# Attention probabilities transposed on VectorE and through GpSimd's DMAs instead of on TensorE, scatter rounds in pairs, and one copy two slots later, in a one-core decoder layer

## The chip, the cores and the metric

The kernel runs on one core of a Trainium2 chip. The metric is the device time of one execution in microseconds (us), the median of three runs. A profile of one further execution gives what each engine did.

## What is computed

One decoder layer for 256 tokens of width 4096, in float32. Cut to what matters here:

```python
def reference(x, ...):                      # x: (1, 256, 4096)
    xn = rmsnorm(h, norm_mix[l])
    h = h + token_mixing(xn, ...)           # w_in, four attention branches, gated merge, w_out
    h = h + peer_ffn(rmsnorm(h, norm_ffn[l]), ...)

# token_mixing: every softmax branch ends in a product of probabilities and values
    p = masked_softmax(s, valid)                          # b (DSA) and c (NSA, three parts), 4 heads
    o = jnp.einsum('btgrk,btkgd->btgrd', p, vg)
    num = jnp.einsum('bscij,bjcsd->bicsd', e, vb)         # d (dilated), 2 heads
    o = jnp.einsum('bhts,bshd->bthd', w, vb)              # a (stick-breaking), 4 heads
# peer_ffn: 128 expert weights per token scattered into a (256, 4096) matrix
    wmat = jnp.zeros(...).at[jnp.arange(B * S)[:, None], experts].add(coef)
    return wmat @ v
```

## The kernel before, in words

**The stream.** All large products take their weights from one stream of 680 chunks (slots). A chunk is 256 rows by 512 columns of a weight matrix. SyncE loads it into one of four ring places (`w_raw`), ScalarE rounds it to `w_hi` (line 1215), VectorE forms the rest `w_lo` (line 1641), and TensorE runs twelve matmuls of 512 columns: high by high (line 688), low by high (691), high by low (695). ScalarE may round chunk s once TensorE has ended chunk s-4, so ScalarE and VectorE run up to three chunks ahead of TensorE. Slots 0 to 175 are the input projection, 176 to 263 the merge of the branches, 264 to 391 the output projection, and then come the query, `peer_u` and `peer_v` products.

**Work between the chunks.** Each engine calls `between(s)` after its part of slot s, and tables of slot numbers at the top of the file say what is done there. So the order on every engine is written out by hand, and semaphores tie the engines together.

**The passes.** `PASSES` lists ten softmax passes: branch b for the two row tiles h = 0, 1 (passes 0 and 1); branch c, three parts per row tile (passes 2 to 7, of which 4 and 7 are the compressed part with 15 keys); branch d (8 and 9). With h = 1 there are two blocks of 128 keys. Pass i starts at slot `PASS_AT[i]`: TensorE makes the scores (`scores`, line 861), VectorE masks them at +3 (`mask_scores`), ScalarE takes exponentials at +4, VectorE normalises at +6 (`normalise`), TensorE transposes the probabilities at +5 (`turn_probs`, line 872; TensorE's +5 lies behind VectorE's +6), ScalarE copies them to `probs_t` at +8 (`copy_probs`), and TensorE multiplies them with the values at +7 (`weigh_values`, lines 884, 888, 894). The sum ends in a bank of PSUM called `side`, is split by `out_hi` and `out_lo` into `ot_*`, and is read by the merge.

**Moves through memory.** The normalised heads of branches c, d and a are already turned without TensorE (`BLOCKED`): VectorE transposes 32x32 blocks (`block_heads`, line 1728), GpSimd issues four DMAs that store the blocks and one that loads them back in another order (`move_heads`, lines 2501 and 2506), and ScalarE copies them to `feat_*` (`copy_heads`, line 1262). For branch a VectorE's part is in slot 182 and ScalarE's in slot 189. TensorE needs the result in slot 189 (`stick_z_scores`).

**Scatter.** From slot 495 on, 32 rounds build `wmat`. VectorE makes one-hot factors (`one_hots`), TensorE runs eight bf16 matmuls per round (`scatter`, line 974), ScalarE and VectorE add the result into `wmat` (`put_gates`, `add_gates`). Two rounds stand in every three slots, each in a slot of its own: round n is at slot 495 + 3n // 2.

Of the kernel before, what the change touches and what calls it, by code (L numbers as in the profile page):

```python
# [160 lines left out]
BLOCKED = {"c": (106, 113, 6, 1), "d": (147, 155, 8, 2), "a": (182, 189, 8, 1)}  # L161
# [13 lines left out]
PASS_AT = (75, 82, 115, 122, 129, 136, 143, 150, 161, 169)  # L175
# [18 lines left out]
ROUND_AT = {SCATTER_AT + n * 3 // 2: n for n in range(ROUNDS)}  # L194
PUT_END = max(ROUND_AT) + LEAD + 1
# [35 lines left out]

def build(nc, io):
# [32 lines left out]
    probs_t = at("probs_t", [P, 2, 4, P], F32, MG0 + 22 * KB)  # L265
    sel_mask = at("sel_mask", [P, NT, S], F32, MG0 + 26 * KB)
# [183 lines left out]
    probs_ready, probs_turned, probs_copied = sems("probs_ready", "probs_turned", "probs_copied")  # L450
    pv_done, out_hi_done, out_lo_done = sems("pv_done", "out_hi_done", "out_lo_done")
# [128 lines left out]
    with nc.Block() as block:  # L580
# [98 lines left out]
        def _(pe):  # L679
# [159 lines left out]
            def scores(i):  # L839
                br, h, part = PASSES[i]  # L840
                if i:
                    pe.wait_ge(probs_copied, i)
                else:
                    pe.wait_ge(index_read, 2)
                if br == "b":
                    pe.wait_ge(turned_copied, len(TURNS))
                else:
                    pe.wait_ge(head_copied, head_parts(br))
                f = feat[br]
                if br == "b":  # L850
# [12 lines left out]
                mm.then_inc(scores_ready, 1)  # L863
# [12 lines left out]
            def weigh_values(i):  # L876
                br, h, part = PASSES[i]
                pe.wait_ge(probs_copied, i + 1)
                if first_part(br, part):
                    done = sum(last_part(p[0], p[2]) for p in PASSES[:i])  # L880
                    if done:
                        pe.wait_ge(out_lo_done, done)
                if (br, part) == ("c", 0):
                    mm = pe.matmul(side[:, 3, :], v_cmp[:], probs_t[0:NCMP, 0, :, :], start=False, stop=True)
                elif br == "d":
                    for hs in range(2):
                        for s in range(h + 1):
                            mm = pe.matmul(side[:, 3, hs * P:(hs + 1) * P],
                                           proj[:, s, D_V + hs * HD:D_V + (hs + 1) * HD],
                                           probs_t[:, s, hs, :], start=(s == 0), stop=(s == h))  # L890
                else:
                    col = {("b", 0): B_V, ("c", 1): C_VS, ("c", 2): C_VW}[br, part]
                    for s in range(h + 1):
                        mm = pe.matmul(side[:, 3, :], proj[:, s, col:col + HD], probs_t[:, s, :, :],
                                       start=(s == 0 and first_part(br, part)), stop=(s == h and last_part(br, part)))
                mm.then_inc(pv_done, 1)

            def stick_z_scores(u):
                pe.wait_ge(head_copied, head_parts("a"))
                if u:  # L900
                    pe.wait_ge(stick_arg, 1)
                else:
                    pe.wait_ge(probs_copied, len(PASSES))
                    pe.wait_ge(out_lo_done, 6)
# [73 lines left out]
            def between(s):  # L978
# [34 lines left out]
                if s in ROUND_AT:  # L1013
                    scatter(ROUND_AT[s])
# [190 lines left out]
        def _(act):  # L1205
# [48 lines left out]
            def copy_heads(br):  # L1254
# [3 lines left out]
                for i in range(parts):  # L1258
                    act.wait_ge(head_moved, 16 * head_parts(br))
                    if br == "c":  # L1260
                        act.wait_ge(cmp_ready, 1)
                    nc.scalar.activation(
# [54 lines left out]
            def copy_probs(i):  # L1317
                br, h, part = PASSES[i]
                heads = 2 if br == "d" else 4
                act.wait_ge(probs_turned, i + 1)  # L1320
                if i:
                    act.wait_ge(pv_done, i)
                else:
                    act.wait_ge(cmp_split, 12)
                if (br, part) == ("c", 0):
                    e = nc.scalar.activation(flat(probs_t[0:NCMP, 0, :, :]), side[0:NCMP, 0, :], ACT.Copy)
                else:
                    for s in range(h + 1):
                        e = nc.scalar.activation(flat(probs_t[:, s, 0:heads, :]), side[:, s, 0:heads * P], ACT.Copy)
                e.then_inc(probs_copied, 1)  # L1330
# [160 lines left out]
            def between(s):  # L1491
# [31 lines left out]
                for i, at_slot in enumerate(PASS_AT):  # L1523
                    if s == at_slot + 4:
                        exponentials(i)
                    if s == at_slot + 8:
                        copy_probs(i)
                    if s == at_slot + 10 and last_part(PASSES[i][0], PASSES[i][2]):
# [41 lines left out]
                if s - LEAD - 1 in ROUND_AT:  # L1570
                    put_gates(ROUND_AT[s - LEAD - 1])
# [64 lines left out]
        def _(dve):  # L1636
# [12 lines left out]
            def norm_piece(br, i):  # L1649
# [8 lines left out]
                if i < 2:  # L1658
# [3 lines left out]
                    if n:  # L1662
                        dve.wait_ge(head_ms_done, n)
                    then(nc.vector.tensor_tensor(tmp, heads, heads, ALU.mult))
# [51 lines left out]
            def block_heads(br):  # L1716
# [3 lines left out]
                if br == "c":  # L1720
                    dve.wait_ge(scores_ready, 2)
                if br == "a":
# [65 lines left out]
            def mask_scores(i):  # L1788
# [5 lines left out]
                dve.wait_ge(scores_ready, i + 1)  # L1794
                if i:
                    dve.wait_ge(probs_turned, i)
# [22 lines left out]
            def normalise(i):  # L1819
# [20 lines left out]
                else:  # L1840
                    q = probs[:, 0:4, 0:nk]
                nc.vector.tensor_tensor(q, q, row_inv[:, 0:heads].unsqueeze(2).broadcast_to([P, heads, nk]), ALU.mult)\
                    .then_inc(probs_ready, 1)

# [324 lines left out]
            def between(s):  # L2169
# [30 lines left out]
                for i, at_slot in enumerate(PASS_AT):  # L2200
# [4 lines left out]
                    if s == at_slot + 11 and last_part(PASSES[i][0], PASSES[i][2]):  # L2205
# [34 lines left out]
                if s - 1 in ROUND_AT:  # L2240
                    one_hots(ROUND_AT[s - 1])
                if s - LEAD - 1 in ROUND_AT:
                    add_gates(ROUND_AT[s - LEAD - 1])
# [227 lines left out]
        def _(pool):  # L2471
# [36 lines left out]

            pool.wait_ge(half_ready, 1)
# [130 lines left out]
```

## Time and profile before

| what | value |
| --- | --- |
| median of 3 runs | 1904.04 us (1901.73 to 1905.06) |
| the profiled execution | 1902.91 us, its span 1901.1 us |
| TensorE matmuls busy | 1895.0 us (100%) |
| VectorE, ScalarE, GpSimd busy | 1469.0, 985.1, 47.2 us |
| share of TensorE in the chain that ended last | 98% |
| granted TensorE clock | 1.000 |
| mean DMA rate | 220 GB/s |

The span runs from the first to the last instruction; the execution's own time is 1.8 us longer. A matmul's duration in the trace overlaps with those around it: what a matmul costs is the distance to the next start. A number in square brackets behind a row is the idle time of the engine just before it, and who ended it.

### The profile page before, as it was taken

What the parts mean: (1) busy time and instruction counts of PE and PEld (TensorE: products, weight loads), DVE (VectorE), ACT (ScalarE), POOL (GpSimd) and SP (SyncE); (2) the same over time, 40 slices, a digit from 0 to 9 for tenths busy, and PEclk for the clock granted to TensorE, in tenths of its full rate; (3) what the DMA queues carried; (4) which work ended last, traced back from release to release, by engine and by line L of the source; (5) the groups of instructions that cost most, each with busy time, mean ns of one, the idle gap of its engine ahead of it and who ended that gap; (6) DMA issues with size and microseconds to landing.
All of it is one profiled execution on the core that took longest, in us unless ns stands there. A gap on an engine that the chain in (4) does not pass through costs nothing.

```text
span 1901.1 us, 25767 instructions
## 1 busy us (share of the span) xinstructions
PE 1895.0 (100%) x8897; PEld 1562.4 (82%) x8897; DVE 1469.0 (77%) x2147; ACT 985.1 (52%) x1207; POOL 47.2 (2%) x69
## 2 busy tenths in 40 slices
PE   9999999999999999999999999999999999999999
PEld 8888888878878888888888888888887788888887
DVE  7578775684566889889765555899988878999897
ACT  7654644444556555546454464444444455555553
POOL 0010010000000000000000000000000000000000
DMA  9986667656565669877887776777766668666664
GB/s 329 337 233 167 167 176 238 175 162 215 173 223 176 188 189 290 272 234 231 260 256 234 216 225 218 233 210 219 218 205 194 196 207 290 221 215 224 214 222 155
DMA packets 200369, 418.46 MB, mean 220 GB/s; under 512 B 46112, under 2 KB 124576, under 8 KB 199488
## 3 DMA queue, kind: packets, MB, share of 16 engines
q1 hardware_dynamic: 174048, 369.35, 62.9%
q10 hardware_dynamic: 20976, 25.19, 4.0%
q0 software_dynamic: 5232, 22.42, 3.3%
q8 instruction: 71, 1.16, 0.2%
q14 instruction: 42, 0.34, 0.1%
HBM read 393.03 MB, written 23.86 MB: 219 GB/s over the span
## 4 chain that ended last, share of the span: by engine, by line
PE 98%; DMA 1%; DVE 0%; issue 0%; ACT 0%; POOL 0%; SPq 0%; ACTq 0%; DVEq 0%; POOLq 0%
PE acc L688 25%; PE acc L691 25%; PE acc L695 25%; PE acc L736 2%; PE acc L738 2%; PE acc L742 2%; PE acc L1168 2%; PE side L1046 1%; PE side L1048 1%; PE side L1047 1%; PE acc L1174 1%; PE acc L1088 1%; PE acc L1087 1%; PE acc L1093 1%; PE side L861 1%; PE side L974 1%
## 5 line engine op out<-in xcount | busy, mean ns | idle before, releaser
L1641 DVE TENSOR_TENSOR w_lo<-w_raw,w_hi 128x1024 fp32r<-128x1024 f32 (+1 forms) x649 | 784.8, 1213 | 381.5 <-ACT w_hi L1215 376.7
L1215 ACT ACTIVATE w_hi<-w_raw 128x1024 fp32r<-128x1024 f32 (+1 forms) x649 | 680.7, 1052 | 701.6 <-PE acc L695 570.8
L688 PE MATMUL acc<-w_hi,xt_hi 128*128 128x512 f32 x1348 | 365.1, 393 | 0.0
L691 PE MATMUL acc<-w_hi,xt_lo 128*128 128x512 f32 x1348 | 360.7, 389 | 0.0
L695 PE MATMUL acc<-w_lo,xt_hi 128*128 128x512 f32 x1348 | 360.5, 389 | 0.0
L691 PEld LDWEIGHTS acc<-w_hi,xt_lo 128*128 128x128 f32 x1348 | 253.1, 188 | 53.2
L695 PEld LDWEIGHTS acc<-w_lo,xt_hi 128*128 128x128 f32 x1348 | 253.1, 188 | 53.0
L688 PEld LDWEIGHTS acc<-w_hi,xt_hi 128*128 128x128 f32 x1348 | 250.6, 188 | 51.9 <-issue 1.8
L688 PE MATMUL acc<-w_hi,x_hi 128*128 128x512 f32 x640 | 175.1, 395 | 0.0
L691 PE MATMUL acc<-w_hi,x_lo 128*128 128x512 f32 x640 | 171.5, 390 | 0.0
L695 PE MATMUL acc<-w_lo,x_hi 128*128 128x512 f32 x640 | 171.4, 390 | 0.0
L695 PEld LDWEIGHTS acc<-w_lo,x_hi 128*128 128x128 f32 x640 | 120.2, 188 | 25.7
L691 PEld LDWEIGHTS acc<-w_hi,x_lo 128*128 128x128 f32 x640 | 120.1, 188 | 25.7
L688 PEld LDWEIGHTS acc<-w_hi,x_hi 128*128 128x128 f32 x640 | 117.2, 188 | 22.2
L1585 ACT ACTIVATE t_hi<-t_raw 128x1024 fp32r<-128x1024 f32 x46 | 47.5, 1057 | 24.3 <-PE acc L1048 16.6
L1371 ACT ACTIVATE gate<-acc 128x512 f32<-128x512 f32 x64 | 34.7, 595 | 39.1 <-PE acc L695 39.1
L2330 DVE TENSOR_TENSOR t_lo<-t_raw,t_hi 128x1024 fp32r<-128x1024 f32 x46 | 54.1, 1217 | 0.0
L688 PE MATMUL acc<-w_hi,zt_hi 128*128 128x512 f32 x128 | 34.4, 391 | 0.0
L691 PE MATMUL acc<-w_hi,zt_lo 128*128 128x512 f32 x128 | 34.2, 389 | 0.0
L695 PE MATMUL acc<-w_lo,zt_hi 128*128 128x512 f32 x128 | 34.2, 389 | 0.0
L1903 DVE TENSOR_TENSOR gate<-acc,gate 128x512 f32<-128x512 f32 x48 | 30.7, 681 | 0.0
L1313 ACT ACTIVATE probs<-probs,small 128x128 f32<-128x128 f32 (+2 forms) x44 | 18.3, 417 | 23.3 <-DVE small L1816 23.2
(385 smaller groups left out, 2064.9 us busy)
## 6 DMA issues: line engine op xcount, KB each, us to landing
w_raw<-in_stream SPq DMA_DIRECT2D x504, 512.0 KB, 4.2
w_raw<-in_w_in SPq DMA_DIRECT2D x16, 496.0 KB, 4.0
w_raw<-in_w_in SPq DMA_DIRECT2D x16, 480.0 KB, 4.5
w_raw<-in_w_in SPq DMA_DIRECT2D x16, 464.0 KB, 3.8
w_raw<-in_w_in SPq DMA_DIRECT2D x16, 448.0 KB, 4.0
w_raw<-in_w_in SPq DMA_DIRECT2D x16, 432.0 KB, 3.8
w_raw<-in_w_in SPq DMA_DIRECT2D x16, 416.0 KB, 4.0
w_raw<-in_w_in SPq DMA_DIRECT2D x16, 400.0 KB, 3.7
```

The source lines that it names most:

```text
L688: pe.matmul(o[h], lhs(k0 + j, h)[0], wh[j], start=first and j == 0, stop=False)
L691: pe.matmul(o[h], lhs(k0 + j, h)[1], wh[j], start=False, stop=False)
L695: mm = pe.matmul(o[h], lhs(k0 + j, h)[0], wl[j], start=False, stop=last and j == 1)
L736: pe.matmul(o, lhs(k0 + j, h)[0], wh[j], start=first and j == 0, stop=False)
L738: pe.matmul(o, lhs(k0 + j, h)[1], wh[j], start=False, stop=False)
L742: mm = pe.matmul(o, lhs(k0 + j, h)[0], wl[j], start=False, stop=last and j == 1)
L1168: pe.matmul(o, xt(2 * kp + j, h)[p], w[0][j], start=kp == 1 and h == 1 and p == 0 and j == 0, stop=False)
L1215: nc.scalar.activation(w_hi[:, slot, 0:width], w_raw[:, slot, 0:width], ACT.Copy).then_inc(hi_ready, 1)
L1371: e = nc.scalar.activation(gate[:, n % 2, h, :], acc[:, 1, h, :], ACT.Sigmoid)
L1585: nc.scalar.activation(flat(hi_tile[:, d]), flat(raw[:, d]), ACT.Copy).then_inc(t_hi_done, 1)
L1641: nc.vector.tensor_tensor(w_lo[:, slot, 0:width], w_raw[:, slot, 0:width], w_hi[:, slot, 0:width].bitcast(F32), ALU.subtract).then_inc(lo_ ...
L2330: nc.vector.tensor_tensor(flat(lo_tile[:, d]), flat(raw[:, d]), flat(hi_tile[:, d]).bitcast(F32), ALU.subtract).then_inc(t_lo_done, 1)
```

## The change

1. The probabilities of eight passes (all but 4 and 7) are no longer transposed on TensorE and copied by ScalarE. VectorE transposes them in 32x32 blocks right behind `normalise` (`block_probs`), GpSimd stores the blocks with four DMAs and loads them with one (`move_probs`), and `weigh_values` reads `probs_in` with a rearranged view, in pieces of 32 elements. The product comes at +10 instead of +7, `out_hi` at +13 and `out_lo` at +14.
2. Passes start six slots apart instead of seven in branches c and d; the head moves of branch d come one slot later. `scores` waits for the maxima of the pass before rather than for its copy.
3. The scatter rounds 2m and 2m+1 both come at slot 495 + 3m.
4. ScalarE's copy of branch a's heads is in slot 191 instead of 189.

```diff
-BLOCKED = {"c": (106, 113, 6, 1), "d": (147, 155, 8, 2), "a": (182, 189, 8, 1)}
+BLOCKED = {"c": (106, 113, 6, 1), "d": (148, 156, 8, 2), "a": (182, 191, 8, 1)}
...
-PASS_AT = (75, 82, 115, 122, 129, 136, 143, 150, 161, 169)
+PASS_AT = (75, 82, 115, 121, 127, 133, 139, 145, 159, 165)
+BY_BLOCK = [i for i, (b, _, part) in enumerate(PASSES) if (b, part) != ("c", 0)]
...
-ROUND_AT = {SCATTER_AT + n * 3 // 2: n for n in range(ROUNDS)}
+ROUND_AT = {SCATTER_AT + 3 * m: (2 * m, 2 * m + 1) for m in range(ROUNDS // 2)}
...
             def scores(i):
                 br, h, part = PASSES[i]
                 if i:
-                    pe.wait_ge(probs_copied, i)
+                    pe.wait_ge(row_max_ready, i)
                 else:
                     pe.wait_ge(index_read, 2)
+                if turned_before(i):
+                    pe.wait_ge(probs_copied, turned_before(i))
...
             def weigh_values(i):
                 br, h, part = PASSES[i]
-                pe.wait_ge(probs_copied, i + 1)
+                if i in BY_BLOCK:
+                    pe.wait_ge(probs_moved, 16 * (blocked_before(i) + 1))
+                else:
+                    pe.wait_ge(probs_copied, turned_before(i) + 1)
...
-                        mm = pe.matmul(side[:, 3, :], proj[:, s, col:col + HD], probs_t[:, s, :, :],
+                        mm = pe.matmul(side[:, 3, :], proj[:, s, col:col + HD],
+                                       probs_in[i][:, :, s].rearrange("p a r t -> p r a t"),
...
-                    if s == at_slot + 5:
+                    if s == at_slot + 5 and i not in BY_BLOCK:
                         turn_probs(i)
-                    if s == at_slot + 7:
+                    if s == at_slot + (10 if i in BY_BLOCK else 7):
                         weigh_values(i)
...
-                if s in ROUND_AT:
-                    scatter(ROUND_AT[s])
+                for n in ROUND_AT.get(s, ()):
+                    scatter(n)
...
+            def block_probs(i):
+
+                br, h, _ = PASSES[i]
+                nk, n = (h + 1) * P, blocked_before(i)
+                q = probs_of[h][:].rearrange("p (s g) k -> p s g k", g=3)[:, :, 0, :] if br == "d" else \
+                    probs_of[h][:, 0:4, 0:nk]
+                dve.wait_ge(probs_ready, i + 1)
+                if n:
+                    dve.wait_ge(probs_stored, 64 * n)
...
+                for s in range(h + 1):
+                    e = nc.vector.transpose(probs_blk[i][:, :, s].rearrange("p b r t -> p r b t"),
+                                            q[:, :, s * P:(s + 1) * P].rearrange("p r (b j) -> p r b j", j=32))
+                e.then_inc(probs_blocked, 1)
...
-                if s - 1 in ROUND_AT:
-                    one_hots(ROUND_AT[s - 1])
-                if s - LEAD - 1 in ROUND_AT:
-                    add_gates(ROUND_AT[s - LEAD - 1])
+                for i in range(2):
+                    if s - i in ROUND_AT:
+                        one_hots(ROUND_AT[s - i][i])
+                    if s - LEAD - 1 - i in ROUND_AT:
+                        add_gates(ROUND_AT[s - LEAD - 1 - i][i])
...
+            def move_probs(i):
+
+                n = blocked_before(i)
+                pool.wait_ge(probs_blocked, n + 1)
+                for a in range(4):
+                    pool.dma_start(probs_d[n][:, :, a, 0:probs_cols(i)].rearrange("b j x -> j b x"),
+                                   probs_blk[i][32 * a:32 * a + 32].rearrange("j b s r t -> j b (s r t)"))\
+                        .then_inc(probs_stored, 16)
+                pool.wait_ge(probs_stored, 64 * (n + 1))
+                if i:
+                    pool.wait_ge(pv_done, i)
+                else:
+                    pool.wait_ge(cmp_split, 12)
+                pool.dma_start(probs_in[i][:].rearrange("p a s r t -> p a (s r t)"),
+                               probs_d[n][:, :, :, 0:probs_cols(i)].rearrange("b j a x -> (b j) a x"))\
+                    .then_inc(probs_moved, 16)
...
             branch_rstd("b")
+            move_probs(0)
+            move_probs(1)
             branch_rstd("c")
...
             move_heads("c")
+            move_probs(2)
+            move_probs(3)
             branch_rstd("d")
+            move_probs(5)
+            move_probs(6)
             move_heads("d")
+            move_probs(8)
+            move_probs(9)
```

On TensorE the first scatter rounds stood like this before (a row is one group of matmuls; `x4` and `x8` count them):

```order
L695 MATMUL acc<-w_lo,x_hi 128x512 x4
L974 MATMUL side<-hot_q,hot_c_170 128x96 x8
L688 MATMUL acc<-w_hi,x_hi 128x512 x4
L691 MATMUL acc<-w_hi,x_lo 128x512 x4
L695 MATMUL acc<-w_lo,x_hi 128x512 x4
L974 MATMUL side<-hot_q,hot_c_171 128x96 x8
L688 MATMUL acc<-w_hi,x_hi 128x512 x4
```

and stand like this now:

```order
L714 MATMUL acc<-w_lo,x_hi 128x512 x4
L999 MATMUL side<-hot_q,hot_c_186 128x96 x8
L999 MATMUL side<-hot_q,hot_c_187 128x96 x8
L707 MATMUL acc<-w_hi,x_hi 128x512 x4
L710 MATMUL acc<-w_hi,x_lo 128x512 x4
```

Two rounds now share one interruption of the stream; lines 707, 710 and 714 are the former 688, 691 and 695.

On GpSimd's queue, between the rsqrt pieces (`small`) of branch d and branch d's head moves, nothing stood before:

```order
L2477 TENSOR_TENSOR small<-small 128x8
L2501 DMA head_blocks_d<-head_blk_d_94 32x4x256 x4
L2501 DMA head_blocks_d<-head_blk_d_95 32x4x256 x4
L2506 DMA head_in_d_96<-head_blocks_d 128x1024
```

and now passes 5 and 6 stand there, and passes 8 and 9 behind the head moves:

```order
L2522 TENSOR_TENSOR small<-small 128x8
L2564 DMA probs_blocks<-probs_blk_68 32x4x256 x4
L2572 DMA probs_in_76<-probs_blocks 128x1024
L2564 DMA probs_blocks<-probs_blk_69 32x4x256 x4
L2572 DMA probs_in_77<-probs_blocks 128x1024
L2546 DMA head_blocks_d<-head_blk_d_110 32x4x256 x4
L2546 DMA head_blocks_d<-head_blk_d_111 32x4x256 x4
L2551 DMA head_in_d_112<-head_blocks_d 128x1024
```

Each load stands behind the four stores of its own pass, and all of it in one queue.

## Rows read from the trace of the kernel before

**Rows 1.** The page: busy us of each engine, share of the span, instructions

```profile
PE 1895.0 (100%) x8897; PEld 1562.4 (82%) x8897; DVE 1469.0 (77%) x2147; ACT 985.1 (52%) x1207; POOL 47.2 (2%) x69
```

**Rows 2.** Waits of TensorE, longest first: total us, times, longest

```profile
PE acc L736 <- DVE rows L1903: 2.1, 1, 2.1
```

**Rows 3.** Chain that ended last, 335 to 352 us (pass 2): start, us, what

```profile
341.01 0.44 PE side L872 x4
...
344.20 0.91 PE acc L688 x4
...
346.92 0.86 PE side L894 x2
```

**Rows 4.** Timeline of TensorE, 404 to 418 us (pass 5): start, us, what

```profile
405.99 1.03 PE L872 MATMUL side<-ident,probs 128*128 128x128 f32 x8
...
409.63 1.07 PE L688 MATMUL acc<-w_hi,xt_hi 128*128 128x512 f32 x4
```

**Rows 5.** Groups of TensorE instructions by form: count, busy us, mean ns

```profile
L894 PE MATMUL side<-probs_t,proj 128*128 128x512 f32 x18 | 8.7, 592 | 0.0
L872 PE MATMUL side<-ident,probs 128*128 128x128 f32 x42 | 5.9, 272 | 0.0
...
L888 PE MATMUL side<-probs_t,proj 128*128 128x128 f32 x12 | 1.7, 274 | 0.0
```

**Rows 6.** Timeline, 1396 to 1412 us: the first two scatter rounds

```profile
1398.52 0.37 PEld L974 LDWEIGHTS side<-hot_q,hot_c 128*128 128x128 bf16 x8 [0.26 <-issue]
1398.52 0.51 PE L974 MATMUL side<-hot_q,hot_c 128*128 128x96 bf16 x8
...
1398.86 1.17 PE L688 MATMUL acc<-w_hi,x_hi 128*128 128x512 f32 x4
...
1401.71 0.51 PE L974 MATMUL side<-hot_q,hot_c 128*128 128x96 bf16 x8
```

**Rows 7.** Timeline of all engines, 536 to 558 us: branch a's heads

```profile
547.59 1.92 ACT L1262 ACTIVATE feat_a<-head_in_a 128x2048 f32<-128x2048 f32 x1 [3.37 <-DMA head_in_a<-head_blocks_a]
...
549.25 1.07 PE L695 MATMUL acc<-w_lo,zt_hi 128*128 128x512 f32 x4
...
552.46 0.71 PE L736 MATMUL acc<-w_hi,ot_b_hi 128*128 128x512 f32 x2 [2.14 <-DVE rows L1903]
```

**Rows 8.** DMA issues by tile: count, KB each, median us to landing

```profile
head_blocks_d<-head_blk_d POOLq DMA_DIRECT2D x8, 128.0 KB, 3.8
head_in_d<-head_blocks_d POOLq DMA_DIRECT2D x2, 512.0 KB, 5.6
head_blocks_a<-head_blk_a POOLq DMA_DIRECT2D x4, 256.0 KB, 6.4
head_in_a<-head_blocks_a POOLq DMA_DIRECT2D x1, 1024.0 KB, 7.5
```

**Rows 9.** Timeline of GpSimd, 200 to 560 us: issuing branch d's DMAs

```profile
421.65 4.43 POOL L2501 DMA_DIRECT2D head_blocks_d<-head_blk_d  x8 [41.18 <-DVE head_blk_d L1728]
```

**Rows 10.** Timeline of VectorE, 380 to 445 us: blocks of heads, and normalising pass 6

```profile
419.77 2.48 DVE L1728 STREAM_TRANSPOSE head_blk_d<-proj 128x512 f32<-128x512 f32 x4
422.18 2.32 DVE L1641 TENSOR_TENSOR w_lo<-w_raw,w_hi 128x1024 fp32r<-128x1024 f32 x2
...
425.02 1.23 DVE L1842 TENSOR_TENSOR probs<-probs,small 128x1024 f32<-128x1024 f32 x1
```

**Rows 11.** Stretch 400:420: length, busy PE, PEld, DVE, ACT, POOL, clock, DMA share, GB/s

```profile
400.00:420.00 20.00, 20.00 (x91) 16.02 (x90) 16.98 (x20) 8.66 (x14) 0.00 (x0) 1.00 0.59 168
```

**Rows 12.** Timeline of VectorE, 1384 to 1425 us: an add of a round; idle time

```profile
1402.41 0.42 DVE L2147 TENSOR_TENSOR wmat<-side,wmat 128x256 f32<-128x256 f32 x1
...
1408.96 1.23 DVE L1641 TENSOR_TENSOR w_lo<-w_raw,w_hi 128x1024 fp32r<-128x1024 f32 x1 [1.22 <-ACT w_hi L1215]
```

**Rows 13.** ScalarE's copy of branch d's heads, in 32-element pieces (min/median/max ns)

```profile
L1262 ACT ACTIVATE feat_d<-head_in_d x2: 1041/1042/1044, 442.4 to 443.3; 128x1024 f32<-128x1024 f32 x2
```

**Rows 14.** The page's costliest groups: ScalarE's rounding of a chunk, contiguous

```profile
L1215 ACT ACTIVATE w_hi<-w_raw 128x1024 fp32r<-128x1024 f32 (+1 forms) x649 | 680.7, 1052 | 701.6 <-PE acc L695 570.8
```

More of the change, by code:

```diff
@@ L229, in last_part, with blocked_before, turned_before @@
     return br != "c" or part == 0
+def blocked_before(i):
+    return sum(n < i for n in BY_BLOCK)
+def turned_before(i):
+    return i - blocked_before(i)
 def build(nc, io):
@@ L265, in build, with probs_tile @@
     probs_t = at("probs_t", [P, 2, 4, P], F32, MG0 + 22 * KB)
+    probs_d = nc.dram_tensor("probs_blocks", (len(BY_BLOCK), 4, 32, 4, NT * 128), F32, kind="Internal").ap()
+    def probs_tile(i, name, to):
+        br, h, _ = PASSES[i]
+        return at(f"{name}{i}", [P, 4, h + 1, 2 if br == "d" else 4, 32], F32, to)
+    probs_blk = {i: probs_tile(i, "probs_blk", MG0 + {"b": 8 if i else 28, "c": 12, "d": 0}[PASSES[i][0]] * KB) for i in BY_BLOCK}
+    probs_in = {i: probs_tile(i, "probs_in", MG0 + 22 * KB) for i in BY_BLOCK}
     sel_mask = at("sel_mask", [P, NT, S], F32, MG0 + 26 * KB)
@@ L889, in weigh_values @@
                                            proj[:, s, D_V + hs * HD:D_V + (hs + 1) * HD],
-                                           probs_t[:, s, hs, :], start=(s == 0), stop=(s == h))
+                                           probs_in[i][:, :, s, hs, :], start=(s == 0), stop=(s == h))
                 else:
@@ L902, in stick_z_scores @@
                 else:
-                    pe.wait_ge(probs_copied, len(PASSES))
+                    pe.wait_ge(row_max_ready, len(PASSES))
                     pe.wait_ge(out_lo_done, 6)
@@ L1261, in copy_heads @@
                         act.wait_ge(cmp_ready, 1)
+                    if br == "d":
+                        act.wait_ge(probs_stored, 64 * blocked_before(8))
                     nc.scalar.activation(
@@ L1317, in copy_probs @@
             def copy_probs(i):
[L1318 to L1330, printed above, removed]
+                act.wait_ge(probs_turned, turned_before(i) + 1)
+                act.wait_ge(pv_done, i)
+                nc.scalar.activation(flat(probs_t[0:NCMP, 0, :, :]), side[0:NCMP, 0, :], ACT.Copy)\
+                    .then_inc(probs_copied, 1)
             def out_hi(i):
@@ L1525, in between @@
                         exponentials(i)
-                    if s == at_slot + 8:
+                    if s == at_slot + 8 and i not in BY_BLOCK:
                         copy_probs(i)
-                    if s == at_slot + 10 and last_part(PASSES[i][0], PASSES[i][2]):
+                    if s == at_slot + (13 if i in BY_BLOCK else 10) and last_part(PASSES[i][0], PASSES[i][2]):
                         out_hi(i)
@@ L1663, in norm_piece @@
                         dve.wait_ge(head_ms_done, n)
+                    if br == "c":
+                        dve.wait_ge(probs_stored, 64)
                     then(nc.vector.tensor_tensor(tmp, heads, heads, ALU.mult))
@@ L1721, in block_heads @@
                     dve.wait_ge(scores_ready, 2)
+                    dve.wait_ge(probs_stored, 128)
                 if br == "a":
@@ L1794, in mask_scores @@
                 dve.wait_ge(scores_ready, i + 1)
+                if turned_before(i):
+                    dve.wait_ge(probs_turned, turned_before(i))
                 if i:
-                    dve.wait_ge(probs_turned, i)
+                    dve.wait_ge(probs_blocked, blocked_before(i))
                 if br == "d":
@@ L2204, in between @@
                         normalise(i)
-                    if s == at_slot + 11 and last_part(PASSES[i][0], PASSES[i][2]):
+                        if i in BY_BLOCK:
+                            block_probs(i)
+                    if s == at_slot + (14 if i in BY_BLOCK else 11) and last_part(PASSES[i][0], PASSES[i][2]):
                         out_lo(i)
@@ L2239, in between @@
                     copy_picks()
-                if s - 1 in ROUND_AT:
-                    one_hots(ROUND_AT[s - 1])
-                if s - LEAD - 1 in ROUND_AT:
-                    add_gates(ROUND_AT[s - LEAD - 1])
+                for i in range(2):
+                    if s - i in ROUND_AT:
+                        one_hots(ROUND_AT[s - i][i])
+                    if s - LEAD - 1 - i in ROUND_AT:
+                        add_gates(ROUND_AT[s - LEAD - 1 - i][i])
                 if s in WEIGH_AT:
@@ L2507, in move_heads, with probs_cols @@
                                    head_d[br][i].rearrange("b j a x -> (b j) (a x)")).then_inc(head_moved, 16)
+            def probs_cols(i):
+                br, h, _ = PASSES[i]
+                return (h + 1) * (2 if br == "d" else 4) * 32
+            def move_probs(i):
[13 more added lines that the diff above has]
+                    .then_inc(probs_moved, 16)
             pool.wait_ge(half_ready, 1)
```

10 lines of the change are left out of this document (8 added, 2 removed).

## The prediction

> **What bounds the kernel now.** I read the page first: TensorE's matmuls are busy for 1895.0 us of a span of 1901.1 [rows 1]. The reader is to see that only what TensorE executes, or waits for, can change the time. Then its waits: it stands for another engine once after the start, 2.1 us in the merge [rows 2]. Everything else is the cost of its own instructions, and for that durations mislead, since matmuls overlap; starts have to be compared. In the chain [rows 3] a chunk of the stream without work between takes 346.92 - 344.20 = 2.72 us. What an interruption costs is the distance between two chunks less that. The granted clock was 1.00, the higher of the two levels, 2.4 GHz, also in the middle of the passes [rows 11].
>
> The sum is made against the profiled execution: 1902.91 us, of which 1.8 lie outside the span. The median of the three runs, 1904.04, is 1.1 above it.
>
> **Transposes leave TensorE.** Four of them, pass 2: from 341.01 to 344.20 is 3.19, less a chunk 0.47 us [rows 3]. Eight, pass 5: from 405.99 to 409.63 is 3.64, less a chunk 0.92 [rows 4]. So one costs (0.92 - 0.47) / 4 = 0.11 us, and the interruption 0.02. The change removes 4, 8, 4, 4, 8, 8, 2 and 4, which are the 42 of line 872 with 128 keys [rows 5]: 42 x 0.1125 + 8 x 0.02 = 4.9 us, all of it on the path.
> The same row gives 272 ns as the duration of one [rows 5]; 42 of these would be 11.4 us. I take the starts, because the eight of pass 5 fill 0.92 us and not 2.2. "TensorE: Matmul & The Clock Gate", Part 4, of the Trainium skill says that a PE-mode transpose takes about 275 ns in a kernel, mostly latency; this trace agrees with the duration but shows that the latency overlaps, so by the page the term would be 11.4, by the rows 4.9.
>
> **The products move from +7 to +10.** Their number and shape stay (18 and 12 matmuls [rows 5]). Before, six products stood in the slot of the next pass's scores and shared its interruption; now none does: 6 x 0.02, 0.1 us lost. Each now reads its moving operand in pieces of 32 elements instead of 512 in a row. No row shows TensorE doing that. From one side it costs nothing: ScalarE reads `head_in` in 32-element pieces in 1042 ns for 1024 elements [rows 13], against 1052 for a contiguous chunk [rows 14]. From the other, a matmul of line 894 stands for 0.43 us (0.86 for two [rows 3]), and twice that is 18 x 0.43 + 12 x 0.11 = 9.1 us more. I take nothing, as rows 13 is nearest; a gain has no reason.
>
> **Scatter in pairs.** Before, round follows round after 1401.71 - 1398.52 = 3.19 us, so one costs 0.47, and its eight matmuls take 1398.86 - 1398.52 = 0.34 of that [rows 6]. The rest, 0.13, is the switch from and to the stream, and 16 of 32 switches go: 2.1 us. Bounds: nothing, if the second round waits for its add; and 16 x 0.26 = 4.2, if all the idle time that weight loading shows before a round [rows 6] counts.
>
> **The copy of branch a's heads, two slots later.** ScalarE waited 3.37 us for the load, then copied for 1.92; TensorE had started the last third of a chunk at 549.25, could have gone on at 549.25 + 2.72 / 3 = 550.16, and went on at 552.46 [rows 7]. That is a stall of 2.3 us. Two slots are 5.4 us, more than the wait of 3.37, so ScalarE rounds chunks meanwhile and finds the data there. TensorE needs the copy after slot 189, which ends 550.16 + 2.72 = 552.9; copying from 547.59 + 2.0 at the latest ends at 551.5. The stall goes whole: 2.3 us. Late next would be the scores of branch a, with 1.4 us to spare.
>
> **What has to stay hidden.** VectorE gets 10.5 transposes of 128x512 at 0.62 (2.48 for four [rows 10]), 6.5 us in all, and ScalarE loses its copies. In its fullest stretch VectorE is busy 16.98 of 20 us [rows 11]; a pass with two blocks adds 1.24 per 17 us or so, and the denser passes about 0.6, so some 18.9 of 20. It runs up to three chunks ahead and can be about 5 us late before TensorE sees it. I count nothing; without this cover each us would be a us.
>
> DMAs: a pass issues five on GpSimd's queue. Four issues take 4 x 0.55 = 2.2 us (4.43 for eight [rows 9]), the stores land after 3.8 to 6.4, the load after 5.6 to 7.5 [rows 8]: 11.6 to 16.1 us. The room: VectorE is in slot +6 when TensorE begins chunk +3; rounding 1.05 [rows 14], `w_lo` 1.2, normalising 1.23 and small pieces, blocks 1.24 [rows 10] take about two chunks; TensorE comes to the product after chunk +10. That leaves six chunks, 16.3 us, and up to 3 more where scores and products of the neighbours lie between. Passes 5 and 6 meet norm pieces on VectorE, so there some 3 us go. The sizes are like branch d's (512 KB) or less, so I take the lower end, and no stall. GpSimd's other duties (rsqrt for c and d, the head moves) wait behind these in its queue; each is wanted several slots later. Added traffic is 5.5 MB in some 300 us, 18 GB/s beside 168 [rows 11]; a weight load has more than a chunk of slack.
>
> **Sum:** 4.9 - 0.1 + 2.1 + 2.3 = 9.2 us less. 1902.91 - 9.2 = 1893.7 for the profiled execution, 1894.8 as a median.
>
> **Rivals.**
> *TensorE waits for some loads.* With the upper end, 16.1, and VectorE 3 us late, passes 5 and 6 stall some 2 us each and two or three others 0.5: 3 to 6 us back, 1898 to 1901. For it: in the merge just such a load was late [rows 7]. Against it: those were 1024 KB, here 256 or 512. Chance 0.17.
> *Part of the smaller terms fails.* The second round of a pair needs the add of the round two before. VectorE makes it in slot 495 + 3m + 2, when TensorE begins chunk 3m - 1; rounding 1.05, `w_lo` 1.23 and two adds of 0.42 [rows 12] are 3.1 us, and TensorE needs it two chunks and eight matmuls later, at 5.8. One us of lateness from the slot before is usual, and a transpose of 1.2 falls there three times: just enough. VectorE has 1.2 us idle in three slots [rows 12]. If the pairs give nothing, or the copy still comes late, the time is 1897. Also the case that the change doesn't do all it says. Chance 0.11.
> *The transposes cost what their duration says.* The gain is 15.7, the time 1888. Chance 0.04: rows 4 speak against it.
> *TensorE reads pieces slowly.* At twice the time the gain is gone, 1904. Chance 0.04.
> *Slower: GpSimd's issues wait for VectorE.* If each of the five issues of a pass first waits out a VectorE instruction of 1.23 us, the chain grows by 6.2 to 17.8 - 22.3 us, in the middle 20; less 16.3 that is a stall of 3.7 in each of eight passes, 30 less 9.2: 1925. It is slower from 17.5 us on (stalls of 9.2 / 8 = 1.2). Against it: eight issues took 4.43 us, 0.55 each, while VectorE ran one `w_lo` behind the other from 422.18 [rows 9, 10]. "SBUF — State Buffer", "SBUF: two separate sides", of the Trainium skill states such a rule: GpSimd can't write descriptors while a VectorE instruction holds the shared port. By that rule the change would lose time; the issues here don't show it. Chance 0.03.
>
> **How the numbers follow.** The forecast holds with 0.61: 1892 to 1897. About 0.2% or 3.8 us is what a measurement of this kernel can tell from no change. Faster by more than that: 0.61 + 0.11 + 0.04 and 0.12 of the first rival, 0.88. Within: 0.05 of the first rival and 0.03 of slow pieces, 0.08. Slower: 0.03 and 0.01, 0.04. The range goes from 1891.5, the upper bound of the pairs and a run at the lower edge of the spread, to 1900, most of the stalls.
>
> **What would show it.** TensorE has 42 transposes fewer, and its starts around a product show no gap; the row of waits shows no wait for `probs_in`. If it does, the DMA chain was longer than the room. Products keep 592 ns; above that, pieces cost. Two rounds start 0.34 apart, and the pair costs 0.81. No idle time stands before line 736's successor near 550 us. GpSimd's issues stay at 0.55. The sum is wrong if the span moves by other than 9 us while these hold.

## The result, and the profile after

The changed kernel takes 1893.71 us, median of five runs (1893.58 to 1895.71). Beside it the kernel before took 1905.06 (five runs, 1901.73 to 1905.19). The ratio is 0.9948, with a 95% interval of 0.9938 to 0.9959: some 10 us less, between 7.8 and 11.8 (the two medians themselves are 11.4 apart). The forecast was 1894.8. In this document every ratio with its interval is against the kernel before.

The profiled executions give a finer comparison, 1902.91 and 1893.71 us. Their spans went from 1901.1 to 1891.9, 9.2 less. The page of the changed kernel, against [rows 1]:

```profile
span 1891.9 us, 25741 instructions
...
PE 1887.2 (100%) x8855; PEld 1560.3 (82%) x8855; DVE 1477.8 (78%) x2159; ACT 979.1 (52%) x1195; POOL 72.1 (4%) x109
```

TensorE has 42 matmuls fewer and is still the bound. VectorE gained 8.8 us of work, GpSimd 25 us, and ScalarE lost 6. None of that shows in the span. The waits of TensorE, longest first (total us, times, longest), against [rows 2]:

```profile
PE side L741 <- DVE warm L2453: 1.3, 1, 1.3
PE acc L726 <- ACT w_hi L1240: 0.7, 1, 0.7
```

Both lie at the start of the kernel. No product waits for `probs_in`, and line 755 (736 before) waits for nobody in the merge. The groups of TensorE by line and shape (busy us, mean ns), against [rows 5]:

```profile
L999 PE MATMUL side<-hot_q,hot_c 128*128 128x96 bf16 x256 | 13.7, 207 | 0.0
...
L918 PE MATMUL side<-probs_in,proj 128*128 128x512 f32 x18 | 8.7, 592 | 0.0
L912 PE MATMUL side<-probs_in,proj 128*128 128x128 f32 x12 | 1.7, 274 | 0.0
```

The products read 32-element pieces in the 592 and 274 ns that they took for contiguous rows. The last two lines stand where 894 and 888 stood. Starts say the same: from the first matmul of pass 1's product to the last third of the chunk behind it is 254.89 - 251.33 = 3.56 us before and 262.92 - 259.36 = 3.56 after.

How much room the loads left is read from GpSimd's timeline (start, us, what, idle time before it) and from the DMA issues (count, KB each, median us to landing), against [rows 8, 9]:

```profile
416.75 2.19 POOL L2564 DMA_DIRECT2D probs_blocks<-probs_blk  x4 [13.43 <-DVE probs_blk L1883]
422.60 0.56 POOL L2572 DMA_DIRECT2D probs_in<-probs_blocks  x1 [3.66 <-DMA probs_blocks<-probs_blk]
```

```profile
probs_blocks<-probs_blk POOLq DMA_DIRECT2D x12, 128.0 KB, 3.0
probs_in<-probs_blocks POOLq DMA_DIRECT2D x3, 512.0 KB, 5.3
```

This is pass 6. GpSimd waits 3.66 us for its stores to land, and the load, issued at 422.60, is there 5.2 us later (the median of the three of its size is 5.3), at 427.8. From the timeline of TensorE, the product that wants it, and the chunks around it:

```profile
428.94 1.07 PE L714 MATMUL acc<-w_lo,xt_hi 128*128 128x512 f32 x4
429.85 1.88 PE L918 MATMUL side<-probs_in,proj 128*128 128x512 f32 x4
431.17 1.49 PE L707 MATMUL acc<-w_hi,xt_hi 128*128 128x512 f32 x4
```

Some 2 us were left, behind a chain of 11.1 (416.75 to 427.8). The same reading for all eight, from the landing of the load to the start of the product, in us:

| pass | 0 | 1 | 2 | 3 | 5 | 6 | 8 | 9 |
| --- | --- | --- | --- | --- | --- | --- | --- | --- |
| chain | 10.8 | 11.2 | 9.7 | 9.5 | 11.8 | 11.1 | 10.3 | 11.1 |
| left | 7.4 | 6.5 | 8.1 | 9.3 | 2.0 | 2.1 | 8.7 | 2.5 |

The full stretch of [rows 11]:

```profile
400.00:420.00 20.00, 20.00 (x90) 15.99 (x89) 17.65 (x22) 9.25 (x16) 2.76 (x5) 1.00 0.76 215
```

VectorE is busy 17.65 of 20 us there; 18.9 was expected. But this isn't its fullest stretch in either kernel. Of the stretches of 20 us taken every 2 us from 370 to 450, the fullest of the kernel before and of the changed one are these:

```profile
394.00:414.00 20.00, 20.00 (x90) 16.02 (x89) 18.37 (x22) 10.59 (x18) 0.00 (x0) 1.00 0.58 160
```

```profile
388.00:408.00 20.00, 20.00 (x90) 16.67 (x89) 19.21 (x23) 6.67 (x11) 2.82 (x5) 1.00 0.70 203
```

So VectorE went from 18.37 to 19.21 of 20 us there. The four issues of pass 6 take 0.55 us each, as before. A pair of scatter rounds, from the chain that ended last, against [rows 6]:

```profile
1390.49 0.91 PE acc L714 x4
1391.40 0.70 PE side L999 x16
1392.09 0.99 PE acc L707 x4
1393.09 0.92 PE acc L710 x4
1394.01 0.92 PE acc L714 x4
1394.93 0.91 PE acc L707 x4
```

1394.93 - 1391.40 = 3.53, less a chunk of 2.72, is 0.81 for a pair; two single rounds cost 0.94.

To split the 9.2 us I subtract starts on TensorE in the timelines: the passes (from the indexer's scores, the first that write `side` from `idx_t`, to the first chunk of the merge), the merge (from there to the scores of branch a), and the stretch from the first scatter round to a fixed product behind the last round. In us:

| kernel | passes | merge | scatter |
| --- | --- | --- | --- |
| before | 341.08 | 41.41 | 223.69 |
| changed | 337.08 | 38.39 | 221.66 |

One product, 0.91 us, moved from the merge's stretch into the passes', so the first two columns are read as a sum: 382.49 and 375.47, 7.0 less. The scatter gives 2.0, the rest 0.15.

### The profile page after: what moved, and what is told of

It reads as the page before. It is cut to its first block, busy times and chain, and to the rows that moved or that the text cites. A ratio compares the mean times of both kernels' runs of the same rounds, so it can differ in the third digit from the quotient of the medians.

```text
span 1891.9 us, 25741 instructions
## 1 busy us (share of the span) xinstructions
PE 1887.2 (100%) x8855; PEld 1560.3 (82%) x8855; DVE 1477.8 (78%) x2159; ACT 979.1 (52%) x1195; POOL 72.1 (4%) x109
## 4 chain that ended last, share of the span: by engine, by line
PE 100%; DMA 0%; ACT 0%; DVE 0%; SPq 0%; issue 0%
PE acc L707 26%; PE acc L710 25%; PE acc L714 25%; PE acc L755 3%; PE acc L757 3%; PE acc L761 3%; PE acc L1193 2%; PE side L1072 1%; PE side L1071 1%; PE side L1073 1%; PE acc L1199 1%; PE acc L1113 1%; PE acc L1112 1%; PE acc L1118 1%; PE side L882 1%; PE side L999 1%
## 5 line engine op out<-in xcount | busy, mean ns | idle before, releaser
L707 PE MATMUL acc<-w_hi,zt_hi 128*128 128x512 f32 x128 | 34.5, 392 | 0.0
```

The source lines that it names most:

```text
L707: pe.matmul(o[h], lhs(k0 + j, h)[0], wh[j], start=first and j == 0, stop=False)
```

## The experiments

The runs below came in two sets, and the last three each by itself. In the first the kernel before took 1903.09 us (27 runs, 1901.17 to 1905.93), in the second 1903.41 (18 runs, 1901.8 to 1906.52). Its first five runs, at 1905.06, were on the high side.

### The pairs alone (pairs_only)

The kernel before with the scatter rounds two by two.

```diff
-ROUND_AT = {SCATTER_AT + n * 3 // 2: n for n in range(ROUNDS)}
-PUT_END = max(ROUND_AT) + LEAD + 1
+ROUND_AT = {SCATTER_AT + 3 * m: (2 * m, 2 * m + 1) for m in range(ROUNDS // 2)}
+PUT_END = max(ROUND_AT) + LEAD + 2
```

> The kernel before with the scatter rounds in pairs and nothing else. Theory (a switch between the stream and bf16 matmuls costs 0.13 us on TensorE, and 16 of 32 go): 2.0 to 2.1 us less, all of it between the first and the last round. Rival (the second round of a pair waits for VectorE's add): less than 1 us less, and TensorE shows a wait before line 974's successor.

Measured: 1901.6 us (11 runs), ratio 0.9991 (0.9982 to 1.0). The scatter stretch is 221.66, 2.03 less, as in the changed kernel. But the span grew to 1902.2, because the merge took 43.75 instead of 41.41. The timeline of TensorE there:

```profile
549.76 1.07 PE L695 MATMUL acc<-w_lo,zt_hi 128*128 128x512 f32 x4
553.72 1.02 PE L736 MATMUL acc<-w_hi,ot_b_hi 128*128 128x512 f32 x2 [2.88 <-DVE rows L1904]
554.53 1.06 PE L738 MATMUL acc<-w_hi,ot_b_lo 128*128 128x512 f32 x2
555.39 1.06 PE L742 MATMUL acc<-w_lo,ot_b_hi 128*128 128x512 f32 x2
```

and the stretches around it (columns as in [rows 11]):

```profile
550.00:555.00 5.00, 2.12 (x8) 1.40 (x7) 3.11 (x4) 4.57 (x6) 0.00 (x0) 0.89 0.20 52
555.00:560.00 5.00, 5.00 (x21) 4.18 (x20) 1.68 (x2) 0.37 (x1) 0.00 (x0) 0.77 0.72 252
```

The edit touches nothing before 1388 us, so this is the stall of [rows 7] in another size: 2.88 us idle instead of 2.14, and behind it pairs of matmuls 0.85 apart where they stood 0.45 to 0.54 apart in the kernel before. The granted clock was 0.89 and 0.77 in these stretches, part of the time at the lower level, 1.2 GHz. The pairs' term is confirmed in its own stretch; the medians alone, 1.5 us apart with an interval of 0 to 3.4, wouldn't do it. It also follows that a span alone can't tell the terms apart.

### The later copy alone (copy_only)

```diff
-BLOCKED = {"c": (106, 113, 6, 1), "d": (147, 155, 8, 2), "a": (182, 189, 8, 1)}
+BLOCKED = {"c": (106, 113, 6, 1), "d": (147, 155, 8, 2), "a": (182, 191, 8, 1)}
```

> The kernel before with ScalarE's copy of branch a's heads in slot 191 instead of 189. Theory (ScalarE stood in its queue for the DMA and held back the rounding of two chunks): 2.3 us less, and no wait of TensorE at line 736 any more. Rival (the wait moves to the scores of branch a, which need the copy after slot 189): about 0.

Measured: 1900.81 us (11 runs), ratio 0.9986 (0.9977 to 0.9995), span 1898.6. The merge takes 39.01, 2.40 less, and line 736 waits for nothing. Alone, the later copy does what the prediction says; the rival, a wait moved to branch a's scores, isn't there.

### The passes alone (blocks_only)

The changed kernel with the old scatter rounds and the copy at slot 189.

```diff
-BLOCKED = {"c": (106, 113, 6, 1), "d": (148, 156, 8, 2), "a": (182, 191, 8, 1)}
+BLOCKED = {"c": (106, 113, 6, 1), "d": (148, 156, 8, 2), "a": (182, 189, 8, 1)}
...
-ROUND_AT = {SCATTER_AT + 3 * m: (2 * m, 2 * m + 1) for m in range(ROUNDS // 2)}
+ROUND_AT = {SCATTER_AT + n * 3 // 2: n for n in range(ROUNDS)}
```

> The changed kernel with the scatter rounds and the copy as before: only the probabilities go through VectorE's blocks and GpSimd's DMAs. Theory (TensorE loses 42 transposes at 0.11 us and waits for nothing new): 4.8 us less than before, and the 2.3 us wait at the merge is still there. Rival (the head start of the copy mattered, or part of the gain was the order of the passes): less than 3 or more than 6.

Measured: 1896.65 us (5 runs), ratio 0.9963 (0.9949 to 0.9977). That is 6.4 less than before and not 4.8, so the rival's condition (more than 6) is met by the medians, though the interval, 4.4 to 9.7, doesn't exclude 4.8. The stretches are clearer: passes and merge sum to 375.46, as in the changed kernel. TensorE's only wait at line 755 in this execution is this:

```profile
PE acc L755 <- ACT w_hi L1240: 0.2, 1, 0.2
```

It lies at 754 us, some 200 us behind the scores of branch a, and has nothing to do with the stall; between 500 and 560 us TensorE waits for nobody. With the copy back at its old slot the stall didn't come back. In ScalarE's timeline the copy stands right behind the rounding:

```profile
538.89 1.06 ACT L1240 ACTIVATE w_hi<-w_raw 128x1024 fp32r<-128x1024 f32 x1
539.84 1.92 ACT L1289 ACTIVATE feat_a<-head_in_a 128x2048 f32<-128x2048 f32 x1
```

In the kernel before it had waited 3.37 us for the load [rows 7]. So the stall went with the passes, too. A wait of 0.7 us at line 1071 (at 806 us), which this execution has and the changed kernel's has not, lies outside these stretches.

### The copy at its old slot, all else changed (copy_189)

```diff
-BLOCKED = {"c": (106, 113, 6, 1), "d": (148, 156, 8, 2), "a": (182, 191, 8, 1)}
+BLOCKED = {"c": (106, 113, 6, 1), "d": (148, 156, 8, 2), "a": (182, 189, 8, 1)}
```

> The changed kernel with only the copy of branch a's heads back in slot 189. Theory A, formed on blocks_only (where the wait at the merge was 0.2 us though the copy stood in slot 189): with the last pass out of the way the heads of branch a are turned 1.7 us earlier against TensorE, so the stall is already gone by that, and this kernel takes the same time as the changed one within 1 us. Theory B, of the prediction (only the later copy takes the stall away): 2.3 us more than the changed kernel.

Measured: 1894.55 us (5 runs; ratio 0.995, 0.9936 to 0.9963). Passes 337.08, merge 38.54: 0.15 above the changed kernel. In this kernel ScalarE waits 1.1 us for the load, and TensorE's waits show none at line 755. Once the passes are moved, the later copy is worth 0.15 us here and nothing in blocks_only, whose merge takes 38.38. Theory A held, though the 0.2 us that it starts from is the wait at 754 us and no remainder of the stall.

### The old kernel with branch d's last passes two slots earlier (early_d)

```diff
-PASS_AT = (75, 82, 115, 122, 129, 136, 143, 150, 161, 169)
+PASS_AT = (75, 82, 115, 122, 129, 136, 143, 150, 159, 167)
```

> The kernel before with passes 8 and 9 (branch d) starting in slots 159 and 167 instead of 161 and 169, nothing else. Theory A (the last pass's product in slot 176 and its split hold ScalarE and VectorE back just before branch a's heads are turned): the wait of TensorE at line 736 falls from 2 or 3 us to under 1, and the time by 1.5 to 2.4. Theory B (only the place of the copy counts, or the DMAs' own duration): no difference.

Measured: 1901.08 us (11 runs), ratio 0.9987 (0.9978 to 0.9996), no wait at line 736. Passes and merge sum to 380.12, against 382.49 before and 380.08 with the later copy alone. The edit takes no transpose from TensorE and leaves the copy of branch a's heads in slot 189; the place of the last passes suffices. VectorE's timeline shows why. In the kernel before, at the start of the merge:

```profile
521.44 1.23 DVE L1641 TENSOR_TENSOR w_lo<-w_raw,w_hi 128x1024 fp32r<-128x1024 f32 x1 [4.99 <-ACT w_hi L1215]
522.58 0.42 DVE L1849 TENSOR_TENSOR ot_d_lo<-side,ot_d_hi 128x256 fp32r<-128x256 f32 x1
...
526.62 2.37 DVE L1728 STREAM_TRANSPOSE head_blk_a<-proj 128x1024 f32<-128x1024 f32 x2
```

and with the passes earlier:

```profile
515.04 0.42 DVE L1849 TENSOR_TENSOR ot_d_lo<-side,ot_d_hi 128x256 fp32r<-128x256 f32 x1
...
520.94 2.36 DVE L1641 TENSOR_TENSOR w_lo<-w_raw,w_hi 128x1024 fp32r<-128x1024 f32 x2 [3.27 <-ACT w_hi L1215]
...
525.78 2.36 DVE L1728 STREAM_TRANSPOSE head_blk_a<-proj 128x1024 f32<-128x1024 f32 x2
```

VectorE stood idle 4.99 us for a rounded chunk before, and 3.27 with the passes earlier. ScalarE was late with the chunk because the split of branch d's last product stood there ahead of a table load and a gate, as its timeline of the kernel before shows:

```profile
517.68 0.38 ACT L1335 ACTIVATE ot_d_hi<-side 128x256 fp32r<-128x256 f32 x1 [1.34 <-PE side L888]
518.08 1.28 ACT L1371 ACT_TABLE_LOAD   x1
519.37 1.09 ACT L1371 ACTIVATE gate<-acc 128x512 f32<-128x512 f32 x2
520.34 2.01 ACT L1215 ACTIVATE w_hi<-w_raw 128x1024 fp32r<-128x1024 f32 x2
```

Waiting for that product (1.34 us) and splitting it (0.38) make the 1.7 us by which the two idle times differ. With the passes earlier the split lies ahead of this place, while the table load and the gate stay.

Branch a's heads were then cut into blocks 12.75 us after the merge's first chunk (526.62 - 513.87); with the passes earlier it is 10.7 (525.78 - 515.09), in the changed kernel 11.0. GpSimd's wait for their stores was also shorter with the passes earlier, 6.77 us instead of 8.26, for a reason that no run shows. Both together brought the issue of the load from 26.2 to 22.6 us after the merge's first chunk, and the copy no longer waited for it.

### The transposes twice (turns_twice)

The 42 transposes of the kernel before are issued twice, into the same place.

```diff
-                for s in range(2 if nk > P else 1):
+                for _, s in [(t, s) for t in range(1 if part == 0 and br == "c" else 2) for s in range(2 if nk > P else 1)]:
```

> The kernel before with each of the 42 transposes with 128 keys issued twice into the same place. By the distance of starts (0.1125 us each): 4.7 us more than before. By the duration in the trace (272 ns each): 11.4 us more.

Measured: 1907.19 us (11 runs), ratio 1.002 (1.0011 to 1.0029). The passes' stretch grew by 345.54 - 341.08 = 4.46, or 0.106 each. By starts 0.1125 was expected, by durations 0.272. The group of these matmuls:

```profile
L872 PE MATMUL side<-ident,probs 128*128 128x128 f32 x84 | 10.5, 272 | 0.0
```

The mean stays 272 ns while the price is 0.106 us: the durations overlap.

### The product two slots earlier (plus8)

The changed kernel with each product at +8 instead of +10, and what reads it as much earlier.

```diff
-                    if s == at_slot + (10 if i in BY_BLOCK else 7):
+                    if s == at_slot + (8 if i in BY_BLOCK else 7):
```

> The changed kernel with the products of the eight passes two slots earlier, at +8 instead of +10 (their split too). Theory (a chain of stores and load of 11 to 12 us, as the changed kernel's trace shows: loads of passes 5, 6 and 9 land 2 to 3 us before their product): TensorE waits at the products of passes 5, 6 and 9, together 6 to 9 us more. Rival (the move is far shorter than its room and would be hidden anyway): 0.

Measured: 1910.69 us (5 runs), ratio 1.0033 (1.002 to 1.0047), 17 us above the changed kernel's median, and a passes' stretch of 352.28, 15.2 more. The expected 6 to 9 us were too few. The waits of TensorE:

```profile
PE side L918 <- DMA probs_in<-probs_blocks: 7.1, 2, 4.3
PE side L912 <- DMA probs_in<-probs_blocks: 3.0, 1, 3.0
```

These are passes 1 (2.77 us), 5 (4.32) and 9 (2.98), 10.1 in all. Two of the three places were expected. Taking away two slots, 5.4 us, turned the 2.0 us of pass 5 and the 2.5 of pass 9 into waits, so the room was as thin there as the timelines say. Pass 6 didn't wait, since TensorE came to its product later by the stall of pass 5 (at 434.96, its load had landed at 428.9). Pass 1 did, though it had 6.5 us left: with the products their splits moved, too, and ScalarE now stood for pass 0's product ahead of pass 1's exponentials:

```profile
233.98 0.60 ACT L1353 ACTIVATE ot_b_hi<-side 128x512 fp32r<-128x512 f32 x1 [5.03 <-PE side L918]
```

VectorE cut pass 1's blocks 3.15 us later for it (at 243.27 instead of 240.12). So the edit doesn't vary the room alone. Most of the other 5 us stands behind the waits. The timeline of TensorE at pass 5, and the two stretches (columns as in [rows 11]):

```profile
413.18 3.78 PE L918 MATMUL side<-probs_in,proj 128*128 128x512 f32 x4 [4.32 <-DMA probs_in<-probs_blocks]
415.98 2.69 PE L707 MATMUL acc<-w_hi,xt_hi 128*128 128x512 f32 x4
418.47 1.20 PE L710 MATMUL acc<-w_hi,xt_lo 128*128 128x512 f32 x4
419.50 1.07 PE L714 MATMUL acc<-w_lo,xt_hi 128*128 128x512 f32 x4
```

```profile
410.00:415.00 5.00, 1.82 (x2) 0.84 (x3) 3.04 (x4) 3.91 (x10) 0.00 (x0) 0.69 0.73 231
415.00:420.00 5.00, 5.00 (x14) 3.29 (x13) 4.60 (x8) 0.00 (x0) 0.00 (x0) 0.63 0.66 162
```

A product and two thirds of a chunk took 419.50 - 413.18 = 6.32 us; for pass 6 in the same run it was 438.52 - 434.96 = 3.56. The granted clock was 0.69 and 0.63 here. Pass 9 shows the same in a smaller size (2.98 us idle, 1.7 more behind it). A wait of 4.32 us thus cost 7.1.

### The block transposes three times (blocks_thrice)

VectorE issues every block transpose of the changed kernel three times.

```diff
-                for s in range(h + 1):
+                for n, s in [(n, s) for n in range(3) for s in range(h + 1)]:
+                    if n and s == 0:
+                        then(e)
```

> The changed kernel with VectorE's block transposes of the probabilities done three times over, 13 us more work for VectorE. Theory (VectorE runs up to three chunks ahead and the work is covered; only the products of passes 5, 6 and 9, whose loads land 2 to 3 us early, can feel 2.5 us more): 0 to 2 us more. Rival (VectorE is already at its limit in the stretch of the passes): 5 us more or above.

Measured: 1898.58 us (6 runs), ratio 0.9968 (0.9956 to 0.998), 4.9 above the changed kernel's median; the passes' stretch grew by 3.3. Here neither theory had the number. The waits of TensorE:

```profile
PE acc L714 <- DVE w_lo L1660: 2.8, 4, 1.3
```

Three of the four lie at passes 5 and 6 (410.81, 423.35, 427.0), at most 1.26 us each and 2.3 together; the fourth, 0.5 us, is at 792 us, far behind the passes. They are for the rest `w_lo` of the weights, not for a product, so the theory's way of stalling was wrong as well. Thus 2.7 us more of VectorE per pass of two blocks is just too much there, and in the other passes it is hidden.

### Both kernels again (before_again1, before_again2, after_again)

The two kernels without an edit, one execution each.

> The kernel before, unchanged, one more profile. Theory (the load of branch a's heads lands at a different moment in every execution, and a wait of TensorE near 3 us is followed by some us at a granted clock below 1.00): the wait at line 736 lies anywhere from 1 to 4 us, the stretch from the merge's first chunk to branch a's scores from 39 to 44 us, above 42 only with a clock below 1.00 there. Rival (the stall is the same 2.3 us in every execution and the spread comes from elsewhere): 41.4 us again.

> As the run before it: the wait at line 736 from 1 to 4 us by the theory, 2.1 by the rival.

> The changed kernel, unchanged, one more profile. Theory: no wait at the merge, the stretch from the merge's first chunk to branch a's scores is 38.4 us again, and the passes' stretch 337.1. Rival (its times spread for the same reason as those before): a wait at the merge or at a product.

Measured: 1902.87, 1902.46 and 1894.6 us. The waits of the first and of the second:

```profile
PE acc L736 <- DVE rows L1903: 1.2, 1, 1.2
```

```profile
PE acc L736 <- DVE rows L1903: 1.4, 1, 1.4
```

| kernel | passes | merge |
| --- | --- | --- |
| before_again1 | 341.07 | 40.46 |
| before_again2 | 341.07 | 40.68 |
| after_again | 337.08 | 38.38 |

The waits of 1.2 and 1.4 us and the stretches of 40.46 and 40.68 lie in the theory's ranges and not at the rival's 2.1 and 41.4. What varies can be read from five executions in which the copy stands in slot 189 behind late passes. The load's issue and landing are counted from the merge's first chunk, in us:

| execution | load issued | time to land | landed | idle time at line 736 |
| --- | --- | --- | --- | --- |
| before_again1 | 26.3 | 6.5 | 32.8 | 1.17 |
| turns_twice | 25.0 | 7.9 | 32.9 | 1.31 |
| before_again2 | 26.3 | 6.6 | 32.9 | 1.39 |
| before | 26.2 | 7.5 | 33.7 | 2.14 |
| pairs_only | 26.1 | 8.4 | 34.5 | 2.88 |

In each the idle time is the landing less 31.5 or 31.6 us. Where the load landed earlier than that, at 29.2 (early_d), 29.5 (blocks_only) and 30.8 (copy_189), TensorE had no idle time there. So the landing of this load sets the stall.

The stall of the kernel before is 1.2, 1.4 or 2.1 us from one execution to the next, and 2.9 in pairs_only, which is the same up to there. The changed kernel repeats to 0.01 us in both stretches of its two profiles; what varies between these is a wait at the very start (0.7 and 1.5 us).

## Why the prediction was right, point by point

**The transposes.** Expected 4.8 us with the interruptions (4.9 less 0.1), found 4.6: passes and merge sum to 375.47, against 380.08 in the kernel before with the stall taken out (copy_only). Doubling them gave 0.106 us each. Starts were the right measure, and the rival by durations is out. The 275 ns that the Trainium skill gives for a transpose ("TensorE: Matmul & The Clock Gate", Part 4) fits the duration, 272 ns, and not the price.

**The pieces.** Nothing, as taken: 592 and 274 ns before and after, and 3.56 us by starts around pass 1's product before and after. The rival of slow pieces is out.

**The pairs.** Expected 2.1, found 2.03 in the stretch, with 0.81 for the pair just as worked out. Neither the second round nor its add was late.

**The chain of DMAs.** The lower end of 11.6 to 16.1 us was right: the eight chains took 9.5 to 11.8 us. The room of pass 6 was 13.1 (416.75 to 429.85), the 16.3 less the 3 named for passes 5 and 6. That pass 9 would be as close wasn't foreseen. No issue waited out a VectorE instruction of 1.23 us: the stores' issues on GpSimd took 552 ns by the median and 757 at most, the loads' 756 and 777. The rule of the Trainium skill ("SBUF — State Buffer", "SBUF: two separate sides") by which VectorE locks GpSimd out of writing descriptors is stated for VectorE instructions in a two-port performance mode. No run shows that an instruction beside these issues was in such a mode, so these rows neither bear the rule out nor speak against it; the prediction's step from the rule to a loss here had no ground. The first rival had two of its places right, passes 5 and 6 (pass 9 is the third), and plus8 shows 5 and 9 stalling once the room shrinks. Its price, counted by the idle time alone, fits stalls of the 2 us that it names: at 2.14 and 2.77 us idle the granted clock stayed at 1.00. At 4.32 us the slower clock behind it adds 2.8.

**VectorE.** That it stays hidden was right, but the reading under it was not: 16.98 of 20 us wasn't its fullest stretch, 394 to 414 us held 18.37. In the stretch of the prediction 17.65 was found where 18.9 was expected; the fullest of the changed kernel holds 19.21. The cover is thinner than "about 5 us late" suggests: that is the whole distance that VectorE may fall behind, and at passes 5 and 6 less than 2.7 of it was unused.

**The stall in the merge.** Size right (2.3 expected, 2.4 found in that execution), cause only half right. The step that failed is "the copy of branch a's heads, two slots later" as the sole owner of the 2.3 us. Either the later copy or the earlier passes removes the stall; in the changed kernel the passes already do, and the later copy adds 0.15 us or nothing (copy_189, blocks_only). The prediction saw the load late and didn't ask what had made it late: on ScalarE the split of branch d's last product, which stood ahead of the chunk that VectorE needed (early_d).

**The sum.** Transposes 4.6, pairs 2.0, stall 2.4 and the rest of 0.15 are 9.2, as forecast. That it met the span to 0.1 us is partly luck: the stall's 2.3 us was read from one execution, and in before_again1 and before_again2 its share is 1.5 to 1.7 us. Against the medians of the larger sets, 1903.09 and 1903.41, the changed kernel is 9.4 to 9.7 us faster.

Open: why the load of branch a's heads takes 6.5 us in one execution and 8.4 in another. Not run alone: the closer spacing of the passes, six slots instead of seven.

## What to carry to other kernels

Cost small matmuls by the distance between starts, never by their durations, and check a term in its own stretch of the timeline when another wait moves the whole span. Where a stall is to be removed, follow the late transfer back to what made it late: an edit elsewhere may already have removed it, and two edits then claim one gain. Where a DMA chain is hidden under a few chunks, measure the room at its tightest pass, and read the granted clock behind a late load before taking its idle time as its price.

## What the runs showed that was not expected

Behind idle time of TensorE of 2.88, 2.98 and 4.32 us the granted clock of the next stretches was 0.63 to 0.89, and the work behind it took up to 2.8 us longer. Behind idle time of 2.14 us [rows 7] and of 2.77 us (plus8, pass 1) the granted clock stayed at 1.00. Against copy_only, the stall in the merge so cost 2.40 us in one execution (2.14 idle) and 4.74 in another (2.88 idle, pairs_only).

Between executions of programs that are the same up to there (the kernel before and pairs_only) the stall differs by 1.7 us idle, and the merge's stretch by 3.3 us (40.46 to 43.75). It goes with the spread of the times: eleven runs of copy_only, without the stall, lie within 2.0 us, eleven of pairs_only, with it, over 3.75.
